# Output stage and last expert tile by column halves

## What was changed

In the output stage the residual, the square, the normalised row, its transposition and the routing matmuls go by halves of 512 columns. The row is multiplied by the scale row (`rows(1)`) before the root is known; behind it one operation for each half multiplies by the reciprocal root and adds the shift row. The squares of a first half are turned into a partial mean plus epsilon by VectorE (`mean_of`), which ScalarE's root takes as its bias. The squares are written to a part of the constants that is not read any more. `m_low(t + 2)` moves behind the shift, and for the last tile `logits_of(t - 1)` ahead of the reciprocal. In the last expert's last tile the matmuls of one column half come before those of the other, and VectorE, and the scatter, take each half by itself; the scatter uses the output as rows of 512 columns, with row numbers that four small operations make.

```diff
@@ -1662,7 +1662,10 @@
         spent = b.sb("spent", [P, 1], ctx=ctx)
-        stat = b.sb("out_stat", [P, 2, 3], ctx=ctx)
+        stat = b.sb("out_stat", [P, 2, 5], ctx=ctx)
+
+        squares = g.const[:, C_M0:C_M0 + T]
+        col_half = lambda h: slice(h * HALF, (h + 1) * HALF)
...
@@ -1731,41 +1734,48 @@
             row(2)
-            def turned_and_part(t):
-                act.wait_ge(sem["tr_ps"], t + 1)
-                if t:
-                    act.wait_ge(sem["part_ps"], t)
-                nc.scalar.activation(h2_t[:, :, :].rearrange("p c n -> p (c n)"), flat_tr,
-                                     ACT.Copy).then_inc(sem["tr_read"], 1)
+            def turned(t):
+                for h in range(2):
+                    act.wait_ge(sem["tr_ps"], 2 * t + h + 1)
+                    if t:
+                        act.wait_ge(sem["part_ps"], t)
+                    nc.scalar.activation(h2_t[:, 4 * h:4 * h + 4, :].rearrange("p c n -> p (c n)"),
+                                         flat_tr[:, col_half(h)], ACT.Copy).then_inc(sem["tr_read"], 1)
+
+            def part_of(t):
                 act.wait_ge(sem["part_ps"], t + 1)
...
+            def square(t, h):
+                act.wait_ge(sem["x1_ready"], 2 * t + h + 1)
+                nc.scalar.activation(squares[:, col_half(h)], x1[:, t % 2, col_half(h)], ACT.Square,
+                                     accum_out=stat[:, t % 2, 3 * h:3 * h + 1]).then_inc(sem["square"], 1)
+
             for t in range(TT):
+                square(t, 0)
                 if t:
-                    turned_and_part(t - 1)
-                act.wait_ge(sem["x1_ready"], t + 1)
-                if t >= 2:
-                    act.wait_ge(sem[f"stored_h2_{t % 2}"], 16 * (t // 2))
-                    act.wait_ge(sem["tr_ps"], t - 1)
-                nc.scalar.activation(h2[:, t % 2, :], x1[:, t % 2, :], ACT.Square,
-                                     accum_out=stat[:, t % 2, 0:1]).then_inc(sem["square"], 1)
-                act.wait_ge(sem["square"], t + 1)
-                nc.scalar.activation(stat[:, t % 2, 1:2], stat[:, t % 2, 0:1], ACT.Sqrt, scale=1.0 / D,
-                                     bias=const[:, C_EPS:C_EPS + 1]).then_inc(sem["std"], 1)
+                    turned(t - 1)
+                    part_of(t - 1)
+                square(t, 1)
+                act.wait_ge(sem["square"], 2 * t + 2)
+                act.wait_ge(sem["mean_of"], t + 1)
+                nc.scalar.activation(stat[:, t % 2, 1:2], stat[:, t % 2, 3:4], ACT.Sqrt, scale=1.0 / D,
+                                     bias=stat[:, t % 2, 4:5]).then_inc(sem["std"], 1)
                 if t + 2 < TT:
...
             nc.scalar.activation(spent[:, :], const[:, C_ONE:C_ONE + 1], ACT.Exp)
-            turned_and_part(TT - 1)
+            turned(TT - 1)
+            part_of(TT - 1)
             act.wait_ge(sem["shifted"], 1)
...
-            act.wait_ge(sem["mix_ps"], TT)
+            act.wait_ge(sem["mix_ps"], 2 * TT)
             for n in range(EARLY_SPLIT):
...
@@ -1801,21 +1811,40 @@
                 x1t, h2t, st = x1[:, t % 2, :], h2[:, t % 2, :], stat[:, t % 2, :]
-                dve.wait_ge(sem["mix_ps"], t + 1)
-                if t >= 2:
-                    dve.wait_ge(sem[f"stored_x1_{t % 2}"], 16 * (t // 2))
-                dve.wait_ge(sem[f"x_in{t % 2}"], 16 * (t // 2 + 1))
-                chain(nc.vector.tensor_tensor(x1t, mix(t), rows(0), ALU.mult))
-                nc.vector.tensor_tensor(x1t, x1t, x[:, t % 2, :], ALU.add).then_inc(sem["x1_ready"], 1)
-                if t + 2 < TT:
-                    m_low(t + 2)
+                for h in range(2):
+                    cols = col_half(h)
+                    dve.wait_ge(sem["mix_ps"], 2 * t + h + 1)
+                    if h == 0:
+                        if t >= 2:
+                            dve.wait_ge(sem[f"stored_x1_{t % 2}"], 16 * (t // 2))
+                        dve.wait_ge(sem[f"x_in{t % 2}"], 16 * (t // 2 + 1))
+                    chain(nc.vector.tensor_tensor(x1t[:, cols], mix(t)[:, cols], rows(0)[:, cols], ALU.mult))
+                    nc.vector.tensor_tensor(x1t[:, cols], x1t[:, cols], x[:, t % 2, cols], ALU.add
+                                            ).then_inc(sem["x1_ready"], 1)
+                    dve.wait_ge(sem["x1_ready"], 2 * t + h + 1)
+                    if h == 0:
+                        dve.wait_ge(sem["rows_ready"], 4)
+                        if t >= 2:
+                            dve.wait_ge(sem[f"stored_h2_{t % 2}"], 16 * (t // 2))
+                            dve.wait_ge(sem["tr_ps"], 2 * t - 2)
+                    chain(nc.vector.tensor_tensor(h2t[:, cols], x1t[:, cols], rows(1)[:, cols], ALU.mult))
+                    if h == 0:
+                        dve.wait_ge(sem["square"], 2 * t + 1)
+                        nc.vector.tensor_scalar(st[:, 4:5], st[:, 0:1], 1.0 / D, const[:, C_EPS:C_EPS + 1],
+                                                ALU.mult, ALU.add).then_inc(sem["mean_of"], 1)
+                if t == TT - 1:
+                    logits_of(t - 1)
                 dve.wait_ge(sem["rows_ready"], 6)
...
                 chain(nc.vector.reciprocal(st[:, 2:3], st[:, 1:2]))
-                chain(nc.vector.scalar_tensor_tensor(out=h2t, in0=x1t, scalar=st[:, 2:3], in1=rows(1),
-                                                     op0=ALU.mult, op1=ALU.mult))
-                nc.vector.tensor_tensor(h2t, h2t, rows(2), ALU.add).then_inc(sem["h2_ready"], 1)
-                if t:
+                for h in range(2):
+                    cols = col_half(h)
+                    nc.vector.scalar_tensor_tensor(out=h2t[:, cols], in0=h2t[:, cols], scalar=st[:, 2:3],
+                                                   in1=rows(2)[:, cols], op0=ALU.mult, op1=ALU.add
+                                                   ).then_inc(sem["h2_ready"], 1)
+                if t + 2 < TT:
+                    m_low(t + 2)
+                if t and t < TT - 1:
                     logits_of(t - 1)
...
@@ -1868,18 +1898,20 @@
             def turn_h2(t):
-                pe.wait_ge(sem["h2_ready"], t + 1)
-                if t:
-                    pe.wait_ge(sem["tr_read"], t)
-                for c in range(KC):
-                    last = nc.tensor.transpose(flat_tr[:, c * P:(c + 1) * P], h2[:, t % 2, c * P:(c + 1) * P], ident)
-                last.then_inc(sem["tr_ps"], 1)
+                for h in range(2):
+                    pe.wait_ge(sem["h2_ready"], 2 * t + h + 1)
+                    if t:
+                        pe.wait_ge(sem["tr_read"], 2 * t + h - 1)
+                    for c in range(4 * h, 4 * h + 4):
+                        last = nc.tensor.transpose(flat_tr[:, c * P:(c + 1) * P], h2[:, t % 2, c * P:(c + 1) * P], ident)
+                    last.then_inc(sem["tr_ps"], 1)
             def route(t):
-                pe.wait_ge(sem["tr_read"], t + 1)
                 if t:
...
                 for c in range(KC):
+                    if c % 4 == 0:
+                        pe.wait_ge(sem["tr_read"], 2 * t + c // 4 + 1)
                     at = ROWS * (c % 4)
...
@@ -1910,7 +1942,7 @@
                                                     start=(c == 0 and m == 0), stop=(c == KC - 1 and m == 2))
-                last.then_inc(sem["mix_ps"], 1)
+                    last.then_inc(sem["mix_ps"], 1)
                 if t == 0:
...
@@ -2100,15 +2135,24 @@
                         low(e, t + SPLIT_AHEAD)
-                dve.wait_ge(tile_done, e * NT + NT)
                 dve.wait_ge(gate_set, e + 1)
...
                 for i in range(2):
+
+                    dve.wait_ge(tile_done, e * NT + NT + (i if last else 0))
                     cols = slice(i * HALF, (i + 1) * HALF)
...
+            chain = Chain(dve, g.dve_chain.sem)
+            chain.n = g.dve_chain.n
+            chain(nc.vector.tensor_copy(row_f[:, 0:1], g.slot_token[:, E - 1:E]))
+            chain(nc.vector.tensor_tensor(row_f[:, 1:2], row_f[:, 0:1], row_f[:, 0:1], ALU.add))
+            nc.vector.scalar_tensor_tensor(out=half_row[:, 0:1], in0=row_f[:, 0:1], scalar=1.0, in1=row_f[:, 0:1],
+                                           op0=ALU.mult, op1=ALU.add).then_inc(chain.sem, 1)
+            nc.vector.scalar_tensor_tensor(out=half_row[:, 1:2], in0=row_f[:, 1:2], scalar=1.0, in1=g.const[:, C_ONE:C_ONE + 1],
+                                           op0=ALU.mult, op1=ALU.add).then_inc(chain.sem, 1)
             dve.wait_ge(gate2_ready, 1)
...
@@ -2132,10 +2176,15 @@
                 pool.sem_inc(y_free, 1)
-                pool.wait_ge(y_ready, 2 * e + 2)
-                nc.gpsimd.indirect_dma_start(out[0], bass.IndirectOffsetOnAxis(g.slot_token[:, e:e + 1], 0),
-                                             y[:, :], None, compute_op=ALU.add).then_inc(scattered, 16)
-            pool.wait_ge(scattered, 16 * E)
+                for i in range(1 if e < E - 1 else 2):
```

(37 more changed lines are left out.)

## What the kernel has to compute

```python
def rms_norm(t, w):
    t32 = t.astype(jnp.float32)
    y = t32 * lax.rsqrt(jnp.mean(t32 * t32, axis=-1, keepdims=True) + NORM_EPS)
    return (y * w.astype(jnp.float32)).astype(t.dtype)

def expert_choice_ffn(h, w_router, w_gate, w_up, w_down):
    ...
    logits = jnp.einsum('bsd,de->bse', h, w_router).astype(jnp.float32)
    affinity = jax.nn.softmax(logits, axis=-1)
    gates, idx = lax.top_k(jnp.swapaxes(affinity, 1, 2), capacity)
    ...
    def run_expert(args):
        ix, gt, wg, wu, wd = args
        xe = h[bidx, ix]
        he = jax.nn.silu(xe @ wg) * (xe @ wu)
        return (he @ wd) * gt[..., None]

    ys = lax.map(run_expert, (idx_e, gates_e, w_gate, w_up, w_down))
    return jnp.zeros_like(h).at[jnp.arange(b)[None, :, None], idx_e].add(ys)

# in reference(), for the one layer:
        x = x + gate1[:, None, :] * mix
        h2 = modulate(rms_norm(x, norm2_w[l]), shift2, scale2)
        ffn = expert_choice_ffn(h2, w_router[l], w_gate[l], w_up[l], w_down[l])
        x = x + gate2[:, None, :] * ffn
```

## Baseline

| what | before |
|---|---|
| time, median of 3 runs (range) | 2182.87 us (2182.64 to 2183.8) |
| the profiled execution's own time | 2185.03 us |
| its span | 2183.1 us |
| TensorE busy | 2069.7 us (95%) |
| VectorE busy | 1612.3 us (74%) |
| ScalarE busy | 1245.2 us (57%) |
| TensorE waits after 1080 us, in all | 2.5 us |

### Its profile

One profiled execution on the slowest core, in us unless ns is written; L12 is line 12 of the kernel. 1 busy time (PEld: TensorE's weight loads), 2 busy tenths in 40 slices (PEclk: granted clock), 3 DMA queues, 4 the chain that ended last, 5 costly groups with the idle time before them and its releaser, 6 DMA issues.

```text
span 2183.1 us, 25951 instructions
## 1 busy us (share of the span) xinstructions
PE 2069.7 (95%) x9987; PEld 1687.2 (77%) x9987; DVE 1612.3 (74%) x1530; ACT 1245.2 (57%) x1135; POOL 150.3 (7%) x105
## 2 busy tenths in 40 slices
PE   6999989999999999997399999999999999999997
PEld 4778777788878777785288888888888888888886
DVE  6777657588865422444688989989899898988985
ACT  4422146277764311333277777777777777777774
POOL 4000000100000000000300000000000000000000
PEclk8999999999999999998599999999999999999999
DMA  8565120211113211136299999999999999999994
GB/s 283 161 185 167 39 58 2 63 44 44 44 44 97 83 44 44 64 122 240 102 354 380 386 382 392 386 385 375 386 393 386 386 383 380 391 383 382 386 380 155
DMA packets 245113, 510.87 MB, mean 234 GB/s; under 512 B 7692, under 2 KB 64312, under 8 KB 245048
## 3 DMA queue, kind: packets, MB, share of 16 engines
q1 hardware_dynamic: 236496, 484.71, 60.6%
q0 software_dynamic: 5952, 18.88, 3.4%
q10 hardware_dynamic: 2600, 6.38, 1.3%
HBM read 486.88 MB, written 16.78 MB: 231 GB/s over the span
## 4 chain that ended last, share of the span: by engine, by line
PE 50%; DMA 0%; DVE 0%; POOL 0%; issue 0%; ACT 0%; DVEq 0%; POOLq 0%
PE ps_gu L2156 32%; PE ps_down L2156 16%; PE ps_turn L2151 2%; DMA moe_x<-h_rows,slot_token 0%; POOL out_x L2136 0%; DVE moe_x_lo L2086 0%; ACT moe_x_hi L2052 0%; DVE moe_y L2108 0%; DVEq L1986 0%; POOLq L1646 0%
## 5 line engine op out<-in xcount | busy, mean ns | idle before, releaser
L2080 DVE TENSOR_TENSOR h_lo<-tiles,h_hi 128x2048 fp32r<-128x2048 f32 x252 | 565.9, 2287 | 73.9 <-ACT h_hi L2047 72.2
L2047 ACT ACTIVATE h_hi<-tiles 128x2048 fp32r<-128x2048 f32 x252 | 468.8, 1911 | 79.1 <-PE ps_down L2156 46.8
L2080 DVE TENSOR_TENSOR third_split<-tiles,third_split 128x2048 fp32r<-128x2048 f32 x128 | 287.4, 2286 | 41.4 <-ACT third_split L2047 40.4
L2047 ACT ACTIVATE third_split<-tiles 128x2048 fp32r<-128x2048 f32 x128 | 238.1, 1911 | 39.0 <-PE ps_down L2156 25.7
L2156 PE MATMUL ps_gu<-h_hi,moe_x_hi 128*128 128x512 f32 x640 | 251.9, 394 | 2.5 <-DVE moe_x_lo L2086 2.5
L2156 PE MATMUL ps_gu<-h_hi,moe_x_lo 128*128 128x512 f32 x640 | 250.3, 391 | 0.0
L2156 PE MATMUL ps_gu<-h_lo,moe_x_hi 128*128 128x512 f32 x640 | 249.9, 391 | 0.0
L2156 PE MATMUL ps_gu<-third_split,moe_x_hi 128*128 128x512 f32 x768 | 239.6, 393 | 0.0
L298 PE MATMUL ps_projected<-h_hi,hi_ring 128*128 128x512 f32 x496 | 194.2, 391 | 4.0 <-DVE lo_ring L285 2.0
L298 PE MATMUL ps_projected<-h_hi,lo_ring 128*128 128x512 f32 x496 | 193.1, 389 | 0.0
L298 PE MATMUL ps_projected<-h_lo,hi_ring 128*128 128x512 f32 x496 | 193.0, 389 | 0.0
(11 more groups left out here) (340 smaller groups left out, 3736.5 us busy)
## 6 DMA issues: line engine op xcount, KB each, us to landing
tiles<-in_w_gate SPq DMA_DIRECT2D x64, 2048.0 KB, 10.0
tiles<-in_w_up SPq DMA_DIRECT2D x64, 2048.0 KB, 10.6
tiles<-in_w_down SPq DMA_DIRECT2D x64, 2048.0 KB, 10.9
tiles<-in_w_ada SPq DMA_DIRECT2D x24, 1024.0 KB, 8.3
tiles<-in_w_in SPq DMA_DIRECT2D x17, 1024.0 KB, 5.5
tiles<-in_w_in SPq DMA_DIRECT2D x16, 512.0 KB, 5.4
tiles<-in_w_lru_branch SPq DMA_DIRECT2D x8, 1024.0 KB, 5.1
v<-v ACTq DMA_DIRECT2D x48, 128.0 KB, 2.4
```

The lines of the kernel that those rows point to most:

```text
L2047: nc.scalar.activation(half(w_hi(t), i), half(raw_tile(g, t), i), ACT.Copy).then_inc(hi_ready, 1)
L2080: nc.vector.tensor_tensor(half(w_lo(t), i), half(raw_tile(g, t), i), half(w_hi(t), i).bitcast(F32), ALU.subtract).then_inc(lo_ready, 1)
```

## A guess before measuring

The prediction took TensorE to bound the first seven output tiles, leaving the last tile's chain and the tail exposed. Gains of 4.7 + 2.1 = 6.8 us gave 2176.0 us, range 2173.4 to 2178.4.

## Timing with the edit

Run time stayed within half a per cent, down by 0.28%.

The kernel takes 2177.63 us (median of 13 runs, 2175.42 to 2181.14), the kernel before in the same comparison 2183.82 us (13 runs, 2181.88 to 2187.17). The ratio is 0.9972, with a 95% interval of 0.9965 to 0.9979: 6.1 us faster, between 4.6 and 7.6 us.

The account below looks back on a forecast made before the run.

Parts of the forecast that it names:

- The first seven tiles: Output stage: bound by TensorE's own matmuls, other engines run under them; halving their instructions should neither gain nor cost.
- The last tile's chain: Output stage, behind the last mix: routing should end about 6.3 us after the mix instead of 11.05, 4.7 us earlier.
- What is won there reaches the end: Behind the routing: selection, gather and experts follow in series, so the 4.7 us gain should reach the end.
- Halving and the early product with the scale row: Last output tile's chain: both are priced within one gain of 4.7 us, with no separate size for either.
- The tail: Behind the last matmul: 0.7 us of VectorE stays, first scatter leaves early, fixed latency stays; estimated gain 2.1 us.
- The strongest other way: Halved operations delay TensorE 1 us in each of eight tiles, scatters cost per row: about 2184.5 us; no own chance given.

## Review

### Why the prediction was right, and where two terms were off

Forecast were 2176.0 us, in a range of 2173.4 to 2178.4, and a gain of 6.8 us; measured were 2177.63 us and a gain of 6.1 us (4.6 to 7.6). The main cause of the outcome is the chain behind the last output tile: with the output stage's change alone the kernel took 0.9977 (0.9967 to 0.9986) of the time before, and its first gather came 52.07 us after VectorE's last scaling of the mix instead of 56.40. The end of the program, behind the last expert's matmuls, adds 1.5 us.

The sum was 1.0 us too large by the profiles (4.3 and 1.5 us against 4.7 and 2.1), in both of its terms and for different reasons.

- *The first seven tiles are bound by TensorE and neither gain nor lose.* Right: from the first mix matmul to the last scaling the profiles show 103.39 us before and 103.33 us after. VectorE issues more and smaller instructions there, and TensorE has the same single wait of 1.2 us in both.
- *The last tile's chain becomes 4.7 us shorter, 6.3 instead of 11.05 us.* Right in mechanism, but 0.4 us too much: 6.73 us, 4.32 gained. VectorE's part came as forecast (the reciprocal ends 2.8 us and the second half's shift 4.2 us behind the last scaling's start). What was too small are TensorE's halves, taken as half of rows that themselves ran at 1.2 GHz (1.97 us for the transposes, 1.08 us for the routing). The transposes end at 5.4 us and not at 5.2; the copy takes 0.6 us as forecast; then the second half of the routing ends 0.7 us behind the copy and not 0.5. Eight routing matmuls take 0.66 us in this trace, where sixteen took 1.08.
- *6.3 us was reached in other executions, and that is luck.* The same output stage took 6.26 us in the kernel with one scatter at the end, and 6.27 us in the one with the scatters' wait for row numbers moved ahead. There the clock was still at 2.4 GHz during the transposes (in the first of the two until 1021.7, with the transposes from 1019.71 to 1021.03), and all eight took 1.32 us. In the kernel after, TensorE's last work on the seventh tile's routing ends at about 1016.6, the clock falls from 2.4 to 1.2 GHz at about 1019.1, just behind the start of the transposes (1018.87), and they take 1.78 us. The forecast reckoned with transposes at 1.2 GHz, and at that clock its sum falls short.
- *What is won there reaches the end, since selection, gather and experts follow in series.* Right: of 4.32 us at the routing's end 4.32 are there at the first gather, and from the gather to the last result's scaling it is 1099.57 us before and 1099.23 us after. Among all seven profiled executions that stretch is 1098.94 to 1100.80 us; the longest, with the wait moved ahead, is also the one whose clock was at 1.2 GHz longest behind the first gather, 15.2 us against 9.3 to 12.0 us.
- *Halving and the early product with the scale row both count.* The forecast did not part them. With the product put back behind the root, the halves kept, the chain took 8.17 us: 1.4 us are the product's, and 2.9 us belong to the halves and the moved small operations together. The early product without halves was not run.
- *The tail, from the last result's scaling to the end, gains 2.1 us.* This term was mis-sized: it measured 1.5 us. VectorE's work there is 0.66 us shorter and the time behind the last issue 6.57 us instead of 7.89, which makes 2.0; but GpSimd starts 0.77 us after its result and not 0.28. The estimate has no term for a later start, and the change puts a second wait, for the row numbers, ahead of each scatter. With that wait moved far ahead the start is 0.28 us again and the tail 8.96 us instead of 11.15, a gain of 2.2 us.
- *The strongest other way, small operations that delay TensorE in each tile and two scatters that cost by the row,* did not come: the tiles together are no longer, and half the bytes are through in 2.5 us instead of 3.9, which is more than half of the time but far from all of it. Its 2184.5 us does not follow from its own terms either: 8 us lost on the tiles against 6.8 us won is 2184.1 us from 2182.87, and 2186.2 us if the tail's 2.1 us go too.

Of the last transfer the windows of the kernel after show the part that does not shrink (columns: window, its length, the five engines' busy time, TensorE's granted clock, DMA share, GB/s):

```profile
2170.20:2170.70 0.50, 0.00 (x0) 0.00 (x0) 0.00 (x0) 0.00 (x0) 0.00 (x0) 0.50 1.55 119
...
2171.70:2172.20 0.50, 0.00 (x0) 0.00 (x0) 0.00 (x0) 0.00 (x0) 0.00 (x0) 0.50 0.72 127
2172.20:2172.70 0.50, 0.00 (x0) 0.00 (x0) 0.00 (x0) 0.00 (x0) 0.00 (x0) 0.50 0.11 16
2172.70:2173.20 0.50, 0.00 (x0) 0.00 (x0) 0.00 (x0) 0.00 (x0) 0.00 (x0) 0.50 0.00 0
...
2175.70:2176.20 0.50, 0.00 (x0) 0.00 (x0) 0.00 (x0) 0.00 (x0) 0.00 (x0) 0.50 0.00 0
```

The second half's 256 KB move from about 2170.2 to 2172.7, 2.5 us, where the whole rows took about 2175.8 to 2179.7, 3.9 us. Then nothing moves until the span ends, for 3.4 us in the kernel before and 3.5 us in the kernel after. The Trainium skill says on its page "DMA: Bandwidth & Descriptors", in the section "Anatomy of one DMA — SWDGE (gpsimd) path", that a transfer has a fixed part, put down mostly to the confirmation of the last bytes, and a part that grows with the bytes. The trace agrees in kind: the moving part falls from 3.9 to 2.5 us with half the bytes, and the quiet part does not. The quiet part also holds the end of the program, so the confirmation by itself is not shown.

### What to carry to other kernels

A pipeline that is bound by one engine hides its other engines' chains in every tile but the last (here eight tiles of 103.4 us in all did not change, and the chain behind them went from 11.05 to 6.73 us): cut the last one into pieces, and move what needs no late scalar (here the product with the scale row) ahead of the late scalar. Do not price a half as half of the whole. Whether the win survives is settled by what follows in series; here one row, the start of the first gather, tells it. Move a wait for values that are ready long before away from the instruction that ends the program (0.5 us here), and compare executions between the same events, not by their spans.

### What was not expected

- A second wait ahead of an indirect scatter, on a semaphore that had its value for over 1000 us, put 0.5 us between the result and GpSimd's start (0.77 against 0.28 us). With the wait moved to the second expert it was gone at both halves and turned up there, at a scatter of whole rows (0.8 us). In the trace the wait for the result is then an instruction of its own, with 0.71 us between it and the scatter; by what mechanism was not tried.
- The granted clock rises and falls at different moments in executions of the same code: in the stretch ahead of the first mix matmul it rose at about 909.9 or about 912.4, worth 1.3 to 1.5 us (4.98 and 5.20 against 6.50 us), and in the last tile it fell at the beginning of the transposes or behind them, worth 0.5 us (6.73 against 6.26 us).
- The arrival at the output stage differed by up to 5.4 us between the profiled executions, which is nearly as much as the change is worth. It arises early: the 2000th matmul starts at 371.7 us in the kernel before and between 1.7 us sooner and 3.8 us later in the others, and from there to the output stage the executions differ by no more than 0.2 us. The cause is open.
